# The last block product of a feed-forward output: three passes or two, and where its row tiles are turned

## The diff under test

The last product now runs in two passes of four chains, as the six before it do. Row tiles 0 to 3 are turned between chunks of these passes, and tiles 4 to 8 all behind the last chain.

```diff
@@ -3589,8 +3589,7 @@
-PASSES = [(n, (2 * x, 2 * x + 1), (0, 1)) for n in range(NMIX - 1) for x in range(2)]
-PASSES += [(NMIX - 1, (0, 1), (0, 1)), (NMIX - 1, (2, 3), (0,)), (NMIX - 1, (2, 3), (1,))]
+PASSES = [(n, (2 * x, 2 * x + 1), (0, 1)) for n in range(NMIX) for x in range(2)]
@@ -3614,7 +3613,7 @@
 def last_pass(n):
-    return 2 * n + 1 if n < NMIX - 1 else len(PASSES) - 1
+    return 2 * n + 1
@@ -3630,11 +3629,11 @@
 S0 = START[first_pass(NMIX - 1)]
-TURN_CHUNK = {S0 + 2: 0, S0 + 4: 1, S0 + 7: 2, S0 + 10: 3, S0 + 14: 4, S0 + 16: 5}
-ROW_CHUNK = {S0 + 4: 0, S0 + 6: 1, S0 + 10: 2, S0 + 13: 3, S0 + 17: 4}
+TURN_CHUNK = {S0 + 2: 0, S0 + 4: 1, S0 + 6: 2, S0 + 8: 3}
+ROW_CHUNK = {S0 + 4: 0, S0 + 6: 1, S0 + 8: 2, S0 + 10: 3}
 STORE_CHUNK = {c + 6: i for c, i in ROW_CHUNK.items() if c + 6 < len(CHUNKS)}
-TURN_NEEDS = [(24, 0)] * 4 + [(24, 6)] * 2 + [(24, 8)] * 3
+TURN_NEEDS = [(24, 0)] * 4 + [(24, 8)] * 5
@@ -4129,7 +4128,7 @@
-                for i in range(5, TILES):
+                for i in range(4, TILES):
                     square(i)
@@ -4509,7 +4508,7 @@
-                for i in range(6, TILES):
+                for i in range(4, TILES):
                     turn(i)
```

## What the kernel has to compute

```python
def rms_norm(x, g):
    xf = x.astype(jnp.float32)
    y = xf * lax.rsqrt(jnp.mean(xf * xf, axis=-1, keepdims=True) + RMS_EPS)
    return (y * g.astype(jnp.float32)).astype(x.dtype)

def swiglu(h, w_ffn_in_l, w_ffn_out_l):
    gu = h @ w_ffn_in_l
    return (jax.nn.silu(gu[..., :D_FF]) * gu[..., D_FF:]) @ w_ffn_out_l
...
        hp = hp + swiglu(rms_norm(hp, g_ffn[l]), w_ffn_in[l], w_ffn_out[l])
...
        hs = hs + swiglu(rms_norm(hs, g_ffn[l]), w_ffn_in[l], w_ffn_out[l])
...
    y_prompt = rms_norm(hp, g_final)
    y_sample = rms_norm(hs, g_final)
```

## Where the time went without the edit

| | before |
|---|---|
| median of 3 runs | 2032.39 us (2029.35 to 2040.74) |
| profiled execution, its own time | 2034.71 us |
| its span | 2032.9 us |
| TensorE matmul busy | 1911.5 us (94%) |
| VectorE busy | 1405.2 us (69%) |
| ScalarE busy | 730.8 us (36%) |
| mean granted clock of TensorE | 0.973 |

### Its profile

One profiled execution on the slowest core, in us unless ns is written; L12 is line 12 of the kernel. 1 busy time (PEld: TensorE's weight loads), 2 busy tenths in 40 slices (PEclk: granted clock), 3 DMA queues, 4 the chain that ended last, 5 costly groups with the idle time before them and its releaser, 6 DMA issues. The chain is left out here.

```text
span 2032.9 us, 36218 instructions
## 1 busy us (share of the span) xinstructions
PE 1911.5 (94%) x13701; PEld 1735.3 (85%) x13701; DVE 1405.2 (69%) x2531; ACT 730.8 (36%) x1488; POOL 885.9 (44%) x885
## 2 busy tenths in 40 slices
PE   6889999999998898898889989899999999999997
PEld 6867788999997697555479987899999999999997
DVE  5037999998988154544357773778777888875675
ACT  5234322122122364343323544642323223343433
POOL 5757766578882055355140370304233454310020
PEclk9999999999999898999799999999999999999999
DMA  5122223236764665220355512057667787687544
GB/s 174 34 66 75 75 87 100 95 129 207 249 200 140 218 214 177 78 63 9 106 157 145 158 53 84 12 196 256 226 223 247 251 293 235 216 281 237 173 137 143
DMA packets 246769, 315.92 MB, mean 155 GB/s; under 512 B 32644, under 2 KB 195236, under 8 KB 245956
## 3 DMA queue, kind: packets, MB, share of 16 engines
q1 hardware_dynamic: 217524, 243.92, 38.0%
q0 software_dynamic: 6032, 43.06, 5.9%
q10 hardware_dynamic: 23040, 26.63, 3.7%
HBM read 235.52 MB, written 105.34 MB: 168 GB/s over the span
## 5 line engine op out<-in xcount | busy, mean ns | idle before, releaser
L1122 PE MATMUL pz<-w_hi,n_hi 128*128 128x384 f32 (+2 forms) x656 | 225.2, 343 | 3.8 <-DVE n_lo L909 3.6
L1122 PE MATMUL pz<-w_lo,n_hi 128*128 128x384 f32 (+2 forms) x656 | 219.0, 334 | 0.0
L1122 PE MATMUL pz<-w_hi,n_lo 128*128 128x384 f32 (+2 forms) x656 | 218.9, 334 | 0.0
L966 DVE MATCH_REPLACE8 sel<-m,sel 128x1024 f32<-128x1024 f32 (+4 forms) x224 | 205.4, 921 | 0.0
L963 DVE MAX8 m<-sel 128x8 f32<-128x1024 f32 (+4 forms) x224 | 197.6, 925 | 0.1
L4461 PE MATMUL p_c<-n_t_hi,blk 128*128 128x264 f32 x1120 | 191.3, 285 | 1.3 <-DVE blk L4139 1.3
L4461 PEld LDWEIGHTS p_c<-n_t_hi,blk 128*128 128x128 f32 x1120 | 159.0, 188 | 1.5 <-issue 1.5
L1122 PEld LDWEIGHTS pz<-w_hi,n_hi 128*128 128x128 f32 x656 | 126.7, 193 | 23.9 <-issue 18.4
L4461 PE MATMUL p_c<-mix_hi,blk 128*128 128x264 f32 x816 | 141.2, 285 | 0.2 <-issue 0.2
L823 POOL TENSOR_TENSOR rot<-z,rope 128x384 f32<-128x384 f32 (+3 forms) x90 | 75.2, 835 | 138.1 <-ACT z L624 131.9
L1128 PE MATMUL pz<-n_hi,w_hi 128*128 128x352 f32 x384 | 125.8, 328 | 3.4 <-ACT z L614 3.1
(11 more groups left out here) (586 smaller groups left out, 5320.6 us busy)
## 6 DMA issues: line engine op xcount, KB each, us to landing
shared<-in_w_in SPq DMA_DIRECT2D x26, 768.0 KB, 4.6
blk_raw<-in_w_ffn_in SPq DMA_DIRECT2D x72, 256.0 KB, 3.7
relu<-z_qb SPq DMA_DIRECT2D x24, 512.0 KB, 5.1
t_s<-h_t SPq DMA_DIRECT2D x44, 264.0 KB, 5.4
h_t<-in_w_ffn_out SPq DMA_DIRECT2D x44, 256.0 KB, 6.1
s_w<-h_t SPq DMA_DIRECT2D x44, 256.0 KB, 3.6
z_b<-z ACTq DMA_DIRECT2D x48, 192.0 KB, 1.9
gates<-z ACTq DMA_DIRECT2D x48, 176.0 KB, 2.9
```

The lines of the kernel that those rows point to most:

```text
L966: dve.match_replace(out=sel[0:r, o:o + n], in_to_replace=m8[0:r, u, :], in_values=sel[0:r, o:o + n], imm_value=PICKED).then_inc(s_rep, 1)
L1122: m = pe.matmul(out, tokens(a, k, i), b[:, n % 2, k, 0:w], start=(k == 0 and p == 0), stop=(k == KC - 1 and p == 2))
```

## Expected

TensorE was taken to set the pace where the change acts, with 3.6 us idle. A tail 7.5 us longer less a last chain 4.3 us earlier gave 3.2 us more, about 2035.5 us; range 2030 to 2041.

## Timing with the edit

The kernel needs nearly the same time, 0.3% more.

| | before | after |
|---|---|---|
| median of 20 runs | 2034.38 us (2028.76 to 2044.31) | 2040.35 us (2031.41 to 2047.59) |
| ratio, after to before | | 1.003, 95% interval 1.0016 to 1.0044 |
| span of the profiled execution | 2032.9 us | 2038.0 us |
| start of turn 1 to the end of the span | 39.16 us | 43.44 us |
| of it, up to the end of the last chain | 25.79 us | 22.94 us |

The kernel became 0.3% slower, 3.3 to 9.0 us by the interval. The last three lines are read from the two timelines: turn 1 (the transposes of row tile 1) is the same event in both kernels, and what the change does lies almost wholly behind it. The stretch from there to the end is 4.28 us longer. It is the better measure for single profiles, because turn 1 itself starts at anything from 1993.2 to 1998.0 us in the six profiles of this study, by stages that no kernel here altered.

The account below looks back on a forecast made before the run.

Parts of the forecast that it names:

- The longer tail: Behind the last chain: four chains drained instead of two, turns 4 and 5 added; about 20.9 us, 7.5 more.
- Turn 5 waits for turn 4's norm: Behind the last chain: both turns use the same accumulator; 4.21 us from one to the other, 4.7 at slower transposes.
- The stalls go with the two-chain chunks: TensorE in the last block product: chunks of four chains last about 2.9 us, so 2.6 us of stalls go.
- The forecast's rival, a slowdown: Stalls stay, VectorE draining four chains between splits, and the last norm waits: 2.6 and some 4 us more, 2042.5; slower 0.04.
- a last norm that waits for a store: In the tail, part of the slowdown case: the last norm waits for a store to free its row buffer, some 4 us.
- The two turns leave the chains: Turns of row tiles 4 and 5 leave the stretch before the last chain's end, about 0.85 us of TensorE each.

## Afterwards

### Why the prediction was nearly right, and which term was off

The main cause of the measured slowdown (ratio 1.003, interval 1.0016 to 1.0044) is that row tiles 4 and 5 are turned (transposed by TensorE) behind the last chain instead of among the chains, where their squares, norms and stores ran beside matmuls. The part behind the last chain grew from 13.37 to 20.50 us. 4.21 us of that is the time from turn 4 to turn 5, which waits 3.14 us for the norm of tile 4; among the chains the same wait cost TensorE 0.23 us. With that reordering alone, and the three passes kept, the kernel took 1.0021 times as long as before (1.0008 to 1.0035), and the stretch from turn 1 (the transposes of row tile 1, the same event in all kernels) to the end grew by 4.19 us; with the whole change it grew by 4.28.

The forecast was 3.2 us more, 2035.5 us from the median known then, as the difference of two terms: 7.5 us more behind the last chain, 4.3 us less ahead of it (2.6 of stalls and 1.7 of turns). Term by term:

- **The longer tail: right.** Said were 3.3 us to drain four chains, 4.7 from turn 4 to turn 5, 9.3 from there to the last store's issue and 3.6 to the end, 20.9 in all. Measured were 3.32, 4.21, 9.43 and 3.54, or 20.50. Turn 4 ran at the full clock in that profile (1.06 us), which explains most of the 4.21 against 4.7.
- **Turn 5 waits for turn 4's norm, as both use one accumulator: right.** The wait was 3.14 us. With tile 5 turned into banks of its own the tail was 17.52 us instead of 20.50. The Trainium skill's page PSUM — Partial Sum Buffer advises in "Summary: rules for kernel authors" to aim matmuls at another bank than the one being read; the trace agrees, with a tail 2.98 us shorter here.
- **The stalls go with the two-chain chunks, 2.6 us: the step that failed.** Of the 2.60 us of idle TensorE ahead of the last chain, 1.99 was spent waiting for chunk splits of the two-chain passes, and 0.60 stood ahead of turns 4 and 5. All of these did go, but a new stall of 2.40 us in one piece came, which the forecast had put at nothing. At the seam of the two passes the third chain needs a bank of the pass before it, and VectorE reaches that bank only after the norm of tile 1 and two chunk splits, which stand ahead of it in its program. With that norm put behind the drain, TensorE was busy for all of the 20.35 us from turn 1 to the last chain, where it had needed 22.94. By the kernel with the reordering alone, the merge brought the last chain forward by 1.35 us and not 2.6: 0.53 us less idle time and 0.82 us less busy time for the same 170 instructions. (Busy time shrinks when breaks go: by 0.19 us more when the seam's went.) The forecast's rival, a slowdown, named this mechanism (stalls that stay because VectorE's drain stands between chunk splits) but gave it little weight. Its sum is also off: 2035.5 with 2.6 and 4 more is 2042.1, not 2042.5. Its other half, a last norm that waits for a store, did not come: that norm began at 2033.16 us, right after its reciprocal at 2032.98.
- **The two turns leave the chains, 1.7 us: nearly right.** With the reordering alone TensorE's busy time up to the last chain fell by 1.83 us, and the last chain came 1.50 us earlier, as 0.33 us of new idle time came in.

Together the last chain came 2.85 us earlier, where 4.3 was forecast. The sum by the traces is 7.13 less 2.85, or 4.28 us, 1.1 more than the forecast 3.2; that it is no further off is partly luck, as the tail came out 0.4 us shorter than said. The medians differ by 5.97 us; the interval, 3.3 to 9.0 us, holds the trace's figure, and no stage ahead of turn 1 is shown to have changed. The time lay in the forecast range (2030 to 2041), close to its upper end.

With both cures, the bank for tile 5 and the later norm, the stretch was 37.47 us, 1.69 below the kernel before, and the time 1.0003 times that of before (0.9990 to 1.0015). So the two waits account for the loss of the change, and without them there is still no gain that the runs can show. Each cure alone also gave a time that the runs can't tell from before (1.0007 and 1.0004), so how the loss divides between the two waits rests on single traces.

### What to carry to other kernels

Work on finished rows that runs beside matmuls is cheap as long as no bank and no chunk split waits behind it on the same engine. Behind the last matmul each step of it is paid in full, and steps that share one buffer can't overlap: count the tail as a chain, buffer by buffer. When passes are merged, look at the seam: whichever engine frees the banks must come to that before its other duties, since the short stalls may go and one long one come in their place. A difference of a few microseconds in 2000 is read from a stretch that begins at the same event in both traces, not from the spans, and then held against the timed ratios, since the clock alone moved such a stretch by 1.6 us.

### What the runs showed of the hardware

A stall can be followed by a loss beyond its length. In the kernel with tile 5 in banks of its own, TensorE waited 2.41 us at the seam, and then the granted clock was 0.69 for 3.9 us and 0.83 for 3 us. These are means: it was 0.50 from 2001 to 2004 us, while TensorE was busy without a break since the stall ended at 1999.08, and 1.00 again from 2004 on. The part from turn 1 to the last chain took 24.54 us. In the changed kernel, with the same instructions there and a wait of 2.40 us, the clock stayed at 1.00 and the part took 22.94 us. Likewise eight transposes after 3.3 us without work took 1.06 us in one profile (granted clock 1.00) and 1.94 in another (0.50), which are the two levels of the clock, 2.4 and 1.2 GHz; in a third, with both cures, they took 1.34. The Trainium skill's page TensorE: Matmul & The Clock Gate, section "What's actually happening", says that the clock has just these two states and that the point of the change to the higher one varies from run to run. The pairs agree with the two states; what they show to vary is the change to the lower one. One profile of each kernel doesn't tell how often a stall of this length costs the extra 1.6 us, nor that the stall is its cause.

The lower level in the kernel with tile 5 in banks of its own, columns as in the windows before (the last three are granted clock, DMA share and GB/s):

```profile
2001.00:2004.00 3.00, 3.00 (x16) 3.00 (x15) 1.78 (x6) 0.08 (x1) 0.00 (x0) 0.50 0.00 0
2004.00:2017.98 13.98, 13.98 (x116) 13.77 (x115) 5.48 (x10) 4.09 (x9) 0.00 (x0) 1.00 0.19 77
```
